# Delta rule, first half turn: another order of the decay, rate and key preparations and of V's transpose

## The chip, the cores and the metric

The kernel runs on all eight NeuronCores of one Trainium2 chip (two dies with four cores each). Each core has five engines with queues of their own: PE (TensorE, the matrix engine), DVE (VectorE), ACT (ScalarE), POOL (GpSimd) and SP (SyncE, which issues transfers). The metric is the device time of the slowest core in microseconds.

## The reference

One layer of a hybrid decoder: an input projection, a state space mixer, an RWKV-7 mixer (the delta rule), an output projection, a convolution FFN and a gated embedding. The change touches the RWKV-7 mixer alone:

```
w = -softplus(-(w0 + tanh(xw) @ w2)) - 0.5;  decay = exp(-exp(w))
a = sigmoid(a0 + xa @ a2)
kk = k * k_k;  kk = kk / max(sqrt(sum(kk * kk)), eps)      # per head of 64
k = k * (1 + (a - 1) * k_a)
# per position t and head:
S = S * w_t + (S @ -kk_t) (kk_t * a_t)^T + v_t k_t^T;   y_t = S r_t
```

It runs over 2048 prompt positions and 64 sample positions with 8 heads of 64.

## The kernel before, in words

Every core goes through the whole prompt, since the state S passes from position to position, but makes outputs for the last 256 positions only. `delta_rule` cuts the prompt into 16 blocks of 128 positions (`TB`), a 17th holds the samples. Block t is a *turn*, and it has two chunks of 64 positions, q = 0 and 1. Turns 0 to 12 need no outputs (*reduced* turns), turns 13 to 15 are *full*.

A chunk is solved with matmuls of 64 by 64 pieces. PE makes the decayed products (AabT, AakT), then the inverse of a triangular matrix by squarings (D2, D4, D8 with sums X2, X3, X4 and their transposes), merges it in two steps (Z32, X32, Z64, X64t), applies it (RH, U), and updates the state (S). V's transpose (Vt) is a product with the identity. Most products are copied from the ring of six PSUM banks by ACT (`copy_out`, lines 2034 and 2039) or masked and summed by DVE (lines 1866 to 1907). The work is staggered: in a *half turn* (t, q) each engine works on the front part of chunk (t, q) and the back part of the chunk before it.

Between these steps stands the preparation of the next block t+1:

- `th` (ACT): tanh of xw, then `w` (PE, lines 2112 and 2113): the low-rank products for w and a, eight matmuls;
- `wt` and `at` (ACT, line 1985): four tanh activations each, on the products for w and for a;
- `kk2` (ACT, line 1976): the four key squares; `ss` (PE, line 2122): their sums per head; `nrm` (ACT, line 1991): the root, with a table load ahead of it;
- `L` (DVE, lines 1818 and 1820): from `wt`, an affine step and a running sum over the chunk, the decay sums;
- `e` (ACT, lines 2002 and 2004): exp of the decay sums, with both signs; in turn 14 and after it waits as well for the r products of POOL (line 1748) of the block before;
- `keys` (POOL, line 1761 on): from `at`.

What decides the order is written out by hand: the lists `PE_HALF`, `DVE_HALF` and `ACT_HALF` hold, for each of the two half turns, the steps in the order in which the engine's queue gets them. Every engine takes its queue in that order, and steps wait on semaphores that count the steps done. A step that comes late so holds up all that stands behind it on its engine. In the second half turn ACT's list begins with the copy of Z32 (line 2034), and PE's X32 needs that copy.

Of the kernel before, what the change touches and what calls it, by code (L numbers as in the profile page):

```python
# [15 lines left out]
D = 1024  # L16
# [69 lines left out]
L = P // GC  # L86
# [944 lines left out]
def dense_tail(nc, ins, outs, u, yb, early, stored):  # L1031
# [21 lines left out]
    with ExitStack() as ctx:  # L1053
# [51 lines left out]
        with nc.Block() as block:  # L1105
# [325 lines left out]

PREP_POOL = ["t", "kp", "rk"]
PREP_DVE = ["ld", "L", "sg", "nmax", "inv", "kkn", "b", "bonus"]
PREP_ACT = ["th", "sx", "wt", "kk2", "at", "e2", "e3", "nrm", "bb", "g"]
PREP_PE = ["w", "a", "ss", "kinv", "bonus", "g"]


# [3 lines left out]

PE_HALF = [("AabT Z32 RH+ X32 AakT D2 RH AqbT Z64 Vt X64t D4 U w D8 S X4 Y+ Y AqkT centred ss squares").split(),
           ("AabT Z32 RH+ X32 AakT D2 RH AqbT Z64 kinv X64t D4 U Vt D8 S X4 spread Y+ Y bonus AqkT g").split()]
DVE_HALF = ["Dt D O X32 Xt32 AakT AqbT Dt2 X64t Dt4 X2 hat_b Dt8 X3 L Sadd X4 Xt S AqkT sg".split(),
            "Dt D O X32 Xt32 inv AakT AqbT Dt2 kkn X64t Dt4 X2 b Dt8 X3 hat_b y_inv Sadd X4 Xt S y_scale y_bonus y_gate bonus AqkT".split()]
ACT_HALF = ["Z32 Bt D2 RH Z64 Kt th D4 U Vt wt D8 kk2 at Y decays e y_centre nrm y_root".split(),
            "Z32 Bt D2 RH Z64 Kt D4 U Vt D8 Y bb g".split()]
WITH_STATE, OPENED = ["RH", "U", "S", "Y"], ["RH", "Y"]  # L1450

# [13 lines left out]
def chunk_order(halves, own, after):  # L1465

    return [[s for s in halves[q] if s in own] + [s for s in halves[1 - q] if s in after] for q in range(2)]


STAGES = chunk_order(PE_HALF, INTRA, OF_BEFORE)  # L1470
DVE_OUT = chunk_order(DVE_HALF, DVE_INTRA, DVE_BEFORE)
ACT_OUT = chunk_order(ACT_HALF, ACT_INTRA, ACT_BEFORE)
COPIED = {"O32t": "O", "O64t": "O", "S": "Sadd"}
# [8 lines left out]
def at(turn, order, name):  # L1482

    early = [s for s in order if s not in STATE_ONLY]
    upto = order.index(name) + 1
    if turn < FULL:
        return turn * len(early) + sum(s not in STATE_ONLY for s in order[:upto])
    return FULL * len(early) + (turn - FULL) * len(order) + upto
# [6 lines left out]
def delta_rule(nc, ins, outs, scratch, home, yb, early, stored):  # L1495

    with ExitStack() as ctx:
        e = Env(nc, ctx, "rw")
# [36 lines left out]
        S = [e.sb(f"S{q}", [P, HP, C]) for q in range(Q)]  # L1535
# [25 lines left out]
        FIRST, SAMPLES = 0, NB  # L1561

        def is_first(t):
            return isinstance(t, int) and t == FIRST
# [40 lines left out]
        def width(t):  # L1605
            return TS if is_samples(t) else TB
# [4 lines left out]
        def v3(buf, W, w=None):  # L1611

            return buf[:, 0:HP * W].rearrange("p (j t) -> p j t", t=W)

        def zv(t, i, n):

            return z[t % 2].rearrange("p (j t) -> p j t", t=TB)[:, i:i + n, 0:width(t)]
# [8 lines left out]
        def chunk_of(t, ap, q):  # L1626
            return ap[:, :, q * C:(q + 1) * C]
# [22 lines left out]
        def chunk_before(t, q):  # L1650

            return (t, 0) if q else (t - 1, 1)
# [8 lines left out]
        for t_, q_ in [(t, q) for t in range(NB + 1) for q in range(Q)]:  # L1661
            for step_ in PE_HALF[q_]:
                name_ = step_.rstrip("+")
# [18 lines left out]
        with nc.Block() as block:  # L1682
            @block.sync
            def _(sp):
                src = scratch["zr"].rearrange("z p t -> p z t")

                def load(t):

                    if t >= 2:
                        sp.wait_ge(prep_pe, at(t - 2, PREP_PE, "a"))  # L1690
                        sp.wait_ge(prep_act, at(t - 2, PREP_ACT, "sx"))
                        sp.wait_ge(prep_dve, at(t - 2, PREP_DVE, "bonus"))
# [23 lines left out]
            def _(pool):  # L1716
# [14 lines left out]
                def hats(t, q):  # L1731
# [4 lines left out]
                    kkn, kp, E2 = (chunk_of(t, v3(B[n], W), q) for n in ("kkn", "kp", "E2"))  # L1736
                    pool.wait_ge(prep_act, at(t, PREP_ACT, "e3"))
                    pool.wait_ge(prep_dve, at(t, PREP_DVE, "kkn"))
# [11 lines left out]
                def keys(s):  # L1750
# [4 lines left out]
                    k, kp, a, t = zv(s, 4, 4), *(v3(B[n], W) for n in ("kp", "a", "t"))  # L1755
                    pool.wait_ge(prep_act, at(s, PREP_ACT, "at"))

# [34 lines left out]
            def _(dve):  # L1792
# [9 lines left out]
                def prepare(s, *steps):  # L1802
# [8 lines left out]
                    def act_did(name):  # L1811
                        dve.wait_ge(prep_act, at(s, PREP_ACT, name))

# [31 lines left out]
                def hat(t, q):  # L1845
# [8 lines left out]

                    dve.wait_ge(prep_act, at(t, PREP_ACT, "e2"))
                    dve.wait_ge(prep_dve, at(t, PREP_DVE, "b"))
# [52 lines left out]
                def finish(t, *steps):  # L1909
# [4 lines left out]
                    def mine(name):  # L1914
                        dve.wait_ge(post_dve, at_end(t, name))

                    for step in steps:
# [6 lines left out]
                        elif step == "dbonus":  # L1924
                            mine("dn")
                            dve.wait_ge(prep_act, at(t, PREP_ACT, "bb"))
                            dve.tensor_tensor(y, y, v3(bonus[t % 2], W), ALU.add).then_inc(post_dve, 1)
# [4 lines left out]
                def half(t, q):  # L1932

                    tb, qb = chunk_before(t, q)
                    for step in DVE_HALF[q]:
                        if not runs(step, t, q):
# [18 lines left out]
            def _(act):  # L1955
# [103 lines left out]
                def half(t, q):  # L2059

                    tb, qb = chunk_before(t, q)
                    for step in ACT_HALF[q]:
                        if not runs(step, t, q):
# [11 lines left out]
                        else:  # L2075
                            prepare(t + 1, step)

                prepare(FIRST, "th", "wt", "kk2", "at", "e", "nrm")
                schedule(half)
                finish(SAMPLES, 0)  # L2080
                finish(SAMPLES, 1)
# [2 lines left out]
            def _(pe):  # L2084
# [4 lines left out]
                def prepare(s, *steps):  # L2089

                    W = width(s)

                    def low_rank(bank_, w, x):
                        for j in range(HP):
                            last = pe.matmul(v3(bank_, W)[:, j, :], w[:, j * P:(j + 1) * P], x, start=True, stop=True)
                        last.then_inc(prep_pe, 1)

                    def dve_did(name):
                        pe.wait_ge(prep_dve, at(s, PREP_DVE, name))

                    def act_did(name):
                        pe.wait_ge(prep_act, at(s, PREP_ACT, name))

                    for step in steps:
                        if step == "w":
                            act_did("th")
                            if not is_first(s):
                                pe.wait_ge(prep_act, at(s - 1, PREP_ACT, "g"))
                                pe.wait_ge(prep_dve, at(s - 1, PREP_DVE, "bonus"))
                            for j in range(HP):  # L2110
                                cols = slice(j * P, (j + 1) * P)
                                last_w = pe.matmul(v3(side[0], W)[:, j], w2[0:HD, cols], B["th"][0:HD, 0:W], start=True, stop=True)
                                last_a = pe.matmul(v3(side[1], W)[:, j], w2[HD:P, cols], zv(s, 12, 1)[HD:P, 0, :], start=True, stop=True)
                            last_w.then_inc(prep_pe, 1)
                            last_a.then_inc(prep_pe, 1)
                        elif step == "ss":
                            act_did("at")
                            if is_full(s - 2):
                                pe.wait_ge(post_act, 2 * full_turns(s - 2) - 1)
                            for j in range(HP):  # L2120
                                for h in HALF:
                                    last = pe.matmul(sum_k[h, 0:W], every4[h, j, h], v3(B["kk2"], W)[h, j], start=(j == 0), stop=(j == HP - 1))
                            last.then_inc(prep_pe, 1)
                        elif step == "kinv":
                            dve_did("inv")
                            for j in range(HP):
                                for h in HALF:
                                    last = pe.matmul(v3(side[1], W)[h, j], spread_k[h, j, h], n8[h, 0:W], start=True, stop=True)
                            last.then_inc(prep_pe, 1)
                        elif step == "g":  # L2130
                            act_did("wt")
                            dve_did("sg")
                            if is_full(s - 2):
                                pe.wait_ge(post_dve, at_end(s - 2, "dn"))
                            low_rank(side[0], g2[:], B["sx"][:, 0:W])
                        elif step == "bonus":
                            dve_did("kkn")
                            pe.wait_ge(prep_pool, at(s, PREP_POOL, "rk"))
                            for j in range(HP):
                                for h in HALF:  # L2140
                                    last = pe.matmul(v3(side[1], W)[h, j], bonus_sum[h, j, h], v3(B["rk"], W)[h, j], start=True, stop=True)
                            last.then_inc(prep_pe, 1)
# [168 lines left out]
                def half(t, q):  # L2311

                    tb, qb = chunk_before(t, q)
                    for step in PE_HALF[q]:
                        if not runs(step, t, q):
# [391 lines left out]
```

## Time and profile before

| what | us |
|---|---|
| median of 3 runs (lowest, highest) | 1210.31 (1207.57, 1220.89) |
| the profiled execution, its time | 1209.56 |
| its span on the slowest core (core 6) | 1207.8 |
| spans of the eight cores | 1197.2 to 1207.8 |
| PE busy in the span | 1070.3 (89%) |
| DVE, ACT, POOL busy | 779.8, 549.6, 351.9 |

The span runs from the first to the last instruction of a core; the time of a run also has what lies around it. The delta rule takes about 465 to 925 us of the span on core 6. A timeline row gives start, length, engine, line, operation, the tiles written and read, the shape and how many instructions the row merges; in brackets is the idle time of the engine ahead of it and what ended it. All rows below are of core 6 unless the group says otherwise.

### The profile page before, as it was taken

To read this page: it belongs to the slowest core of one execution; us is meant where nothing else is said; L and a number is where in the kernel's file an instruction comes from. 1 tells how busy PE (TensorE), PEld (TensorE's weight loads), DVE (VectorE), ACT (ScalarE), POOL (GpSimd) and SP (SyncE) were. 2 spreads that over 40 slices of the span, in tenths; PEclk is the share of its full clock that TensorE was granted. 3 is DMA by queue.
4 is the path that set the end of the run, shared out by engine and by line. 5 is a ranking of instruction groups with operands and counts; after the bars stand their busy time and mean duration, and the time that the engine had idled before them with its cause. 6 is when DMAs were issued, how large, how long until landed. Compare 5 with 4: busy or idle time off the path is not lost. (4 is left out here: it accounts for less than half of the span.)

```text
span 1207.8 us, 33745 instructions; the slowest of 8 cores (1197.2 to 1207.8 us)
## 1 busy us (share of the span) xinstructions
PE 1070.3 (89%) x14354; PEld 1026.4 (85%) x14354; DVE 779.8 (65%) x1550; ACT 549.6 (46%) x1127; POOL 351.9 (29%) x512
## 2 busy tenths in 40 slices
PE   5899799999998376998999989999896799999996
PEld 5899799999987266888888888888885799999996
DVE  5677767944548825766767667765654578886453
ACT  5243233235633245556555665555433454444452
POOL 0002598801965003232322323332210023331000
PEclk9899899999988687999999999999998899999998
DMA  7725552545432610100001000111202545556641
GB/s 206 208 71 129 130 174 94 121 141 149 118 94 71 152 47 2 42 23 23 23 23 42 23 22 24 33 36 31 70 4 64 203 140 177 188 179 191 182 152 37
DMA packets 124966, 115.84 MB, mean 96 GB/s; under 512 B 30464, under 2 KB 111488, under 8 KB 124800
## 3 DMA queue, kind: packets, MB, share of 16 engines
q1 hardware_dynamic: 124816, 113.68, 32.9%
q8 instruction: 114, 1.87, 0.6%
q14 instruction: 36, 0.29, 0.1%
HBM read 95.77 MB, written 16.71 MB: 93 GB/s over the span
## 5 line engine op out<-in xcount | busy, mean ns | idle before, releaser
L1015 PE MATMUL in_pp<-in_x_hi,in_w_hi 128*128 128x416 f32 (+1 forms) x352 | 133.3, 379 | 30.2 <-DVE in_w_lo L815 30.2
L1016 PE MATMUL in_pp<-in_x_lo,in_w_hi 128*128 128x416 f32 (+1 forms) x352 | 126.9, 360 | 0.0
L1017 PE MATMUL in_pp<-in_x_hi,in_w_lo 128*128 128x416 f32 (+1 forms) x352 | 126.5, 359 | 0.0
L1364 PE MATMUL tail_bank<-tail_xn_hi,tail_w_hi 128*128 128x264 f32 (+1 forms) x416 | 120.4, 289 | 0.0
L1364 PE MATMUL tail_bank<-tail_xn_hi,tail_w_lo 128*128 128x264 f32 (+1 forms) x416 | 118.7, 285 | 0.0
L1364 PE MATMUL tail_bank<-tail_xn_lo,tail_w_hi 128*128 128x264 f32 (+1 forms) x416 | 118.6, 285 | 0.0
L2173 PE MATMUL rw_ring<-rw_XD,rw_Dpt 64*64 64x128 f32 (+1 forms) x1584 | 93.5, 256 | 18.8 <-DVE rw_XD L1894 18.2
L2034 ACT COPY rw_XD<-rw_ring 128x256 f32<-128x256 f32 x132 | 48.7, 369 | 122.2 <-PE rw_ring L2173 118.6
L1246 DVE TENSOR_TENSOR tail_w_lo<-early_raw,tail_w_hi 128x1024 fp32r<-128x1024 f32 (+1 forms) x65 | 77.7, 1196 | 35.3 <-ACT tail_w_hi L1169 35.1
L1015 PEld LDWEIGHTS in_pp<-in_x_hi,in_w_hi 128*128 128x128 f32 x352 | 69.5, 197 | 35.1 <-DVE in_w_lo L815 21.6
L2173 PEld LDWEIGHTS rw_ring<-rw_XD,rw_Dpt 64*64 64x64 f32 x1584 | 75.2, 134 | 27.3 <-DVE rw_XD L1894 16.3
L742 ACT ACTIVATE home_zo<-in_zrow,in_rest 128x416 f32<-128x416 f32 (+1 forms) x50 | 31.8, 636 | 137.5 <-issue 79.1
L1866 DVE STREAM_TRANSPOSE rw_Dpt<-rw_XD 128x256 f32<-128x256 f32 x99 | 43.8, 443 | 74.1 <-ACT rw_XD L2034 74.1
L815 DVE TENSOR_TENSOR in_w_lo<-home_raw,in_w_hi 128x1024 fp32r<-128x1024 f32 x38 | 60.5, 1591 | 47.1 <-ACT in_w_hi L709 46.5
L1364 PEld LDWEIGHTS tail_bank<-tail_xn_lo,tail_w_hi 128*128 128x128 f32 x416 | 78.7, 189 | 0.2
L1364 PEld LDWEIGHTS tail_bank<-tail_xn_hi,tail_w_lo 128*128 128x128 f32 x416 | 78.8, 189 | 0.0
L1364 PEld LDWEIGHTS tail_bank<-tail_xn_hi,tail_w_hi 128*128 128x128 f32 x416 | 78.4, 189 | 0.2
L1169 ACT CAST tail_w_hi<-early_raw 128x1024 fp32r<-128x1024 f32 (+1 forms) x65 | 65.6, 1025 | 23.3 <-PE tail_bank L1364 17.7
L1364 PE MATMUL tail_bank<-tail_f_hi,tail_w_hi 128*128 128x264 f32 (+1 forms) x240 | 71.6, 298 | 4.7 <-DVE tail_f_lo L1297 4.7
L1015 PE MATMUL in_pp<-drive_x,in_w_hi 128*128 128x416 f32 x208 | 73.6, 354 | 0.0
L1016 PE MATMUL in_pp<-drive_x,in_w_hi 128*128 128x416 f32 x208 | 72.9, 351 | 0.0
L1017 PE MATMUL in_pp<-drive_x,in_w_lo 128*128 128x416 f32 x208 | 72.2, 347 | 0.0
(414 smaller groups left out, 2951.4 us busy)
## 6 DMA issues: line engine op xcount, KB each, us to landing
home_raw<-in_w_in SPq DMA_DIRECT2D x38, 512.0 KB, 4.5
early_raw<-in_w_gate SPq DMA_DIRECT2D x22, 512.0 KB, 3.6
scratch_zr<-home_zo SPq DMA_DIRECT2D x36, 208.0 KB, 2.4
early_raw<-in_w_down SPq DMA_DIRECT2D x12, 512.0 KB, 4.6
early_raw<-in_w_val SPq DMA_DIRECT2D x11, 512.0 KB, 3.6
tail_raw<-in_w_val SPq DMA_DIRECT2D x11, 512.0 KB, 3.4
home_raw<-scratch_zr SPq DMA_DIRECT2D x7, 576.0 KB, 4.3
rw_z<-scratch_zr SPq DMA_DIRECT2D x6, 576.0 KB, 4.3
```

The source lines that it names most:

```text
L742: act.activation(zo[:, place(i), 0:W], zrow[q % 2][:, 1:1 + W], ACT.Copy, scale=rest[:, z:z + 1]).then_inc(own_ready, 1)
L815: dve.tensor_tensor(w[b % 2][1][:], raw[raw_of(b)], w[b % 2][0][:].bitcast(F32), ALU.subtract).then_inc(w_lo, 1)
L1015: pe.matmul(out, wh[:, k, :], of_slot(xh, x, k), start=(k == 0), stop=False)
L1016: pe.matmul(out, wh[:, k, :], of_slot(xl, x, k), start=False, stop=False)
L1017: mm = pe.matmul(out, wl[:, k, :], of_slot(xh, x, k), start=False, stop=(k == KD - 1))
L1169: act.copy(w[i % NSLOT][0][:, 0:n, :], raw[i % NRAW][:, 0:n, :]).then_inc(w_hi, 1)
L1246: dve.tensor_tensor(lo[:, 0:n, :], raw[i % NRAW][:, 0:n, :], hi[:, 0:n, :].bitcast(F32), ALU.subtract).then_inc(w_lo, 1)
L1364: mm = pe.matmul(out, l, r, start=first and k == 0 and j == 0, stop=last and k == n - 1 and j == 2)
L1866: dve.transpose(out, in_).then_inc(dve_out[q], 1)
L2034: act.copy(M[q]["Dp"], b[:, :, C:] if stage in ("D4", "D8") else b).then_inc(act_out[q], 1)
L2173: last = pe.matmul(out[h, j, :], l[h, j], by, start=alone or (opens and n == 0 and j == 0), stop=alone or (closes and n == len(terms) - 1 ...
```

## The change

Four lists change, one wait and the call for the first block. The diff, cut to its core:

```
-PREP_ACT = ["th", "sx", "wt", "kk2", "at", "e2", "e3", "nrm", "bb", "g"]
+PREP_ACT = ["th", "sx", "at", "kk2", "wt", "e2", "e3", "nrm", "bb", "g"]
...
-ACT_HALF = ["Z32 Bt D2 RH Z64 Kt th D4 U Vt wt D8 kk2 at Y decays e y_centre nrm y_root".split(),
+ACT_HALF = ["Z32 Bt D2 RH Z64 Kt th D4 U at D8 Vt kk2 wt Y decays e y_centre nrm y_root".split(),
...
                         elif step == "ss":
-                            act_did("at")
+                            act_did("kk2")
...
-                prepare(FIRST, "th", "wt", "kk2", "at", "e", "nrm")
+                prepare(FIRST, "th", "at", "kk2", "wt", "e", "nrm")
```

In the first lists of `PE_HALF` and `DVE_HALF` one step each moves: on PE `Vt` from ahead of `X64t` to behind `D8`, on DVE `L` from behind `X3` to behind `Xt`. The second half turns keep their order.

ACT, first half turn of a reduced turn, one piece of the difference (line 2034 is the copy of D8, line 1976 the squares, 2023 `decays`, 2002 the first exp):

```order
 L2039 COPY rw_U<-rw_ring 128x256
-L2039 COPY rw_Vt<-rw_ring 128x256
-L1985 ACTIVATE rw_p_w<-rw_side,home_derived 128x128 x4
-L2034 COPY rw_XD<-rw_ring 128x4x64
+L1985 ACTIVATE rw_p_a<-rw_side,home_derived 128x128 x4
+L2034 COPY rw_XD<-rw_ring 128x4x64
+L2039 COPY rw_Vt<-rw_ring 128x256
 L1976 ACTIVATE rw_p_kk<-home_raw,home_cols 128x128 x4
-L1985 ACTIVATE rw_p_a<-rw_side,home_derived 128x128 x4
+L1985 ACTIVATE rw_p_w<-rw_side,home_derived 128x128 x4
 L2023 COPY rw_pc<-rw_grown 128x8
 L2002 ACTIVATE rw_p_E<-rw_p_L 128x512
```

The tanh groups of w and a have changed places, and V's copy now stands between D8's copy and the squares.

DVE, the same half turn (lines 1818 and 1820 are `L`, 1902 the state's sum, 1898 the sum X4, 1866 its transpose, 1907 the state's decay):

```order
 L1894 TENSOR_TENSOR rw_XD<-rw_ring,rw_XD 128x4x64
-L1818 TENSOR_SCALAR rw_p_w<-rw_p_w 128x512
-L1820 SCALAR_TENSOR_TENSOR rw_p_L<-rw_seg,rw_p_w 128x512
-L1902 TENSOR_TENSOR rw_S<-rw_ring,rw_S 128x256
-L1898 TENSOR_TENSOR rw_XD<-rw_ring,rw_XD 128x4x64
-L1866 STREAM_TRANSPOSE rw_Xt<-rw_XD 128x256
+L1902 TENSOR_TENSOR rw_S<-rw_ring,rw_S 128x256
+L1898 TENSOR_TENSOR rw_XD<-rw_ring,rw_XD 128x4x64
+L1866 STREAM_TRANSPOSE rw_Xt<-rw_XD 128x256
+L1818 TENSOR_SCALAR rw_p_w<-rw_p_w 128x512
+L1820 SCALAR_TENSOR_TENSOR rw_p_L<-rw_seg,rw_p_w 128x512
 L1907 TENSOR_TENSOR rw_S<-rw_S,rw_pc 128x256
```

The decay sums now come three steps later.

PE, from D8 to `ss` in the change (rw_XD,rw_Dpt 64x128 is D8, home_x,home_raw is V's transpose, then the two terms of S, X4 and `ss`):

```order
 L2173 MATMUL rw_ring<-rw_XD,rw_Dpt 64x128 x8
 L2173 MATMUL rw_ring<-home_x,home_raw 64x64 x8
 L2173 MATMUL rw_ring<-rw_U,rw_Bt 64x64 x8
 L2173 MATMUL rw_ring<-rw_Vt,rw_Kt 64x64 x8
 L2173 MATMUL rw_ring<-rw_XD,rw_Dpt 64x64 x8
 L2122 MATMUL rw_side<-rw_p_kk,home_x 64x128 x8
```

V's transpose, which stood ahead of X64t, is now the first product behind D8. The queues of POOL and SP are the same in both kernels.

## Rows read from the trace of the kernel before

**Rows 1.** Busy times by stretch: stretch, its length, PE, PEld, DVE, ACT, POOL, clock, DMA.

```profile
490.00:790.00 300.00, 271.76 (x6655) 257.98 (x6653) 207.01 (x477) 174.23 (x468) 90.97 (x133) 1.00 0.11 29
615.00:640.00 25.00, 22.66 (x563) 21.54 (x561) 17.25 (x41) 14.55 (x39) 7.45 (x11) 1.00 0.10 27
1000.00:1100.00 100.00, 100.00 (x815) 100.00 (x815) 84.58 (x157) 47.00 (x70) 32.35 (x87) 1.00 0.57 182
```

**Rows 2.** Timeline of PE: X32, then X64t, D8, X4, `ss`, AabT, RH+, X32.

```profile
602.22 0.68 PE L2173 MATMUL rw_ring<-rw_XD,rw_Xt 64*64 64x64 f32 x16 [0.49 <-ACT rw_XD L2034]
...
617.13 0.68 PE L2173 MATMUL rw_ring<-rw_Xt,rw_Dpt 64*64 64x64 f32 x16
...
620.17 1.09 PE L2173 MATMUL rw_ring<-rw_XD,rw_Dpt 64*64 64x128 f32 x16
...
622.61 0.68 PE L2173 MATMUL rw_ring<-rw_XD,rw_Dpt 64*64 64x64 f32 x16 [0.42 <-DVE rw_XD L1894]
623.93 1.09 PE L2122 MATMUL rw_side<-rw_p_kk,home_x 64*64 64x128 f32 x16 [0.63 <-ACT rw_p_a L1985]
624.85 1.04 PE L2173 MATMUL rw_ring<-rw_IaT,rw_bT 64*64 64x128 f32 x16
...
626.19 0.63 PE L2173 MATMUL rw_ring<-rw_Vt,rw_AakT 64*64 64x64 f32 x16
627.32 0.68 PE L2173 MATMUL rw_ring<-rw_XD,rw_Xt 64*64 64x64 f32 x16 [0.50 <-ACT rw_XD L2034]
```

**Rows 3.** Timeline of ACT in the same turn: Z64's copy to Z32's copy.

```profile
616.61 0.37 ACT L2039 COPY rw_Dpt<-rw_ring 128x256 f32<-128x256 f32 x1
...
620.27 1.14 ACT L1985 ACTIVATE rw_p_w<-rw_side,home_derived 128x128 f32<-128x128 f32 x4 [0.44 <-PE rw_side L2113]
621.31 0.37 ACT L2034 COPY rw_XD<-rw_ring 128x256 f32<-128x256 f32 x1
621.58 1.28 ACT L1976 ACTIVATE rw_p_kk<-rw_z,home_cols 128x128 f32<-128x128 f32 x4
622.75 1.12 ACT L1985 ACTIVATE rw_p_a<-rw_side,home_derived 128x128 f32<-128x128 f32 x4
...
624.17 0.63 ACT L2002 ACTIVATE rw_p_E<-rw_p_L 128x512 f32<-128x512 f32 x1 [0.21 <-DVE rw_p_L L1820]
...
625.34 1.28 ACT L1991 ACT_TABLE_LOAD   x1
...
626.81 0.37 ACT L2034 COPY rw_XD<-rw_ring 128x256 f32<-128x256 f32 x1
```

**Rows 4.** Timeline of DVE in the same turn: the two steps of the decay sums.

```profile
622.39 0.41 DVE L1818 TENSOR_SCALAR rw_p_w<-rw_p_w 128x512 f32<-128x512 f32 x1
622.83 1.23 DVE L1820 TENSOR_TENSOR_SCAN rw_p_L<-rw_seg,rw_p_w 128x512 f32<-128x512 f32 x1
```

**Rows 5.** Waits of 465 to 815 us: who for whom, total us, times, longest.

```profile
PE rw_ring L2173 <- ACT rw_XD L2034: 6.9, 14, 0.5
...
ACT rw_p_E L2002 <- DVE rw_p_L L1820: 2.8, 14, 0.2
```

**Rows 6.** Timelines of ACT, POOL and PE in turn 14: tanh of a, E; r product; `ss`, squares, AabT, Z32.

```profile
831.98 1.12 ACT L1985 ACTIVATE rw_p_a<-rw_side,home_derived 128x128 f32<-128x128 f32 x4
...
835.34 0.63 ACT L2002 ACTIVATE rw_p_E<-rw_p_L 128x512 f32<-128x512 f32 x1 [0.62 <-DVE rw_p_sx L1829]
...
834.38 0.88 POOL L1748 TENSOR_TENSOR rw_rT<-home_raw,rw_grown 128x256 f32<-128x256 f32 x1 [7.90 <-PE rw_ring L2173]
...
837.61 1.58 PE L2122 MATMUL rw_side<-rw_p_kk,home_x 64*64 64x128 f32 x16 [1.81 <-ACT rw_ysq L2054]
...
841.91 0.66 PE L2173 MATMUL rw_ring<-rw_XD,rw_DO 64*64 64x64 f32 x16
```

**Rows 7.** Busy times by stretch, as in rows 1: core 6, then core 0.

```profile
838.00:840.00 2.00, 2.00 (x25) 2.00 (x22) 0.00 (x0) 1.04 (x2) 1.71 (x2) 0.52 0.00 0
...
820.00:850.00 30.00, 26.51 (x638) 24.24 (x636) 17.88 (x42) 15.75 (x42) 8.72 (x12) 1.00 0.16 32
```

More of the change, by code:

```diff
@@ L1433 @@
 PREP_DVE = ["ld", "L", "sg", "nmax", "inv", "kkn", "b", "bonus"]
-PREP_ACT = ["th", "sx", "wt", "kk2", "at", "e2", "e3", "nrm", "bb", "g"]
+PREP_ACT = ["th", "sx", "at", "kk2", "wt", "e2", "e3", "nrm", "bb", "g"]
 PREP_PE = ["w", "a", "ss", "kinv", "bonus", "g"]
-PE_HALF = [("AabT Z32 RH+ X32 AakT D2 RH AqbT Z64 Vt X64t D4 U w D8 S X4 Y+ Y AqkT centred ss squares").split(),
+PE_HALF = [("AabT Z32 RH+ X32 AakT D2 RH AqbT Z64 X64t D4 U w D8 Vt S X4 Y+ Y AqkT centred ss squares").split(),
            ("AabT Z32 RH+ X32 AakT D2 RH AqbT Z64 kinv X64t D4 U Vt D8 S X4 spread Y+ Y bonus AqkT g").split()]
-DVE_HALF = ["Dt D O X32 Xt32 AakT AqbT Dt2 X64t Dt4 X2 hat_b Dt8 X3 L Sadd X4 Xt S AqkT sg".split(),
+DVE_HALF = ["Dt D O X32 Xt32 AakT AqbT Dt2 X64t Dt4 X2 hat_b Dt8 X3 Sadd X4 Xt L S AqkT sg".split(),
             "Dt D O X32 Xt32 inv AakT AqbT Dt2 kkn X64t Dt4 X2 b Dt8 X3 hat_b y_inv Sadd X4 Xt S y_scale y_bonus y_gate bonus AqkT".split()]
-ACT_HALF = ["Z32 Bt D2 RH Z64 Kt th D4 U Vt wt D8 kk2 at Y decays e y_centre nrm y_root".split(),
+ACT_HALF = ["Z32 Bt D2 RH Z64 Kt th D4 U at D8 Vt kk2 wt Y decays e y_centre nrm y_root".split(),
             "Z32 Bt D2 RH Z64 Kt D4 U Vt D8 Y bb g".split()]
```

## The prediction, made before the changed kernel ran

> **What bounds the kernel now.** I read the page first: PE is busy for 89% of the span, and its chain of waits is mostly matmuls of the tail. All edits lie in the delta rule, so I took the table of busy times by stretch next: in the middle of the rule (490 to 790 us) the clock is full, but PE is busy for only 22.66 of 25.00 us; from 1000 to 1100 us, in the tail, PE is solid [rows 1]. Whatever the rule loses moves the tail back by the same amount.
>
> Then the timelines of one turn, engine by engine. X32 of two second half turns in a row start at 602.22 and 627.32, so a turn takes 25.10 us. PE stands still in it at few places: 0.42 us ahead of X4, 0.63 ahead of `ss` and 0.50 ahead of X32 [rows 2]. The reader should see what the last of these waits for. ScalarE works its list strictly as written: tanh of w, copy of D8, key squares, tanh of a, E, decays, table load, norm, and only then the copy of Z32, which X32 needs [rows 3]. Within this list, E waits for the decay sums of VectorE. They finish at 622.83 + 1.23 = 624.06, because tanh of w was done long before, and E starts at 624.17, only 0.30 us behind the last tanh [rows 3, 4]. So the sums now run beside the key squares and tanh of a. The table of waits says that this is no single case: E waits for the sums 14 times (2.8 us in all), and X32 for the copy of Z32 14 times (6.9 us) [rows 5]. In those 14 turns any later E is a later X32, one for one.
>
> **The change, part by part.** No instruction is added or dropped; I follow one of the 14 turns up to X32.
>
> V's transpose product leaves its place ahead of X64t. That frees nothing there: X64t needs Z64's copy, which runs from 616.61 to 616.98, and starts at 617.13 [rows 2, 3]. D4, U, the two low-rank products and D8 therefore keep their times. Tanh of a takes the place of tanh of w at 620.27 with the same length (1.12 against 1.14), so D8's copy also stays at 621.31 [rows 3].
>
> Behind D8, PE now makes V's product. D8 starts at 620.17 and a product of its shape passes PE in 624.85 - 623.93 = 0.92, so V's starts at 621.09 and ends, with the 0.63 of a product of its own shape (RH+), at 621.72 [rows 2]. Its copy used to run ahead of the low-rank tanh, where ScalarE still had 0.44 idle [rows 3]. Now it starts at 621.77 (D8's own hand-over to ScalarE was 0.05). The squares follow a copy by 621.58 - 621.31 = 0.27, so they start at 622.04, 0.46 later than now. Tanh of w follows the squares by 622.75 - 621.58 = 1.17, at 623.21, and ends 1.12 later, at 624.33 [rows 3].
>
> Only then can VectorE make the decay sums. X3, the state's sum, X4 and Xt, now all ahead of them, are done by then (X4's product ends at 622.61 + 0.68 = 623.29 and its sum and transpose need less than 1 us). The affine step starts at 624.38, the scan 0.44 later and takes 1.23: 626.05 [rows 4]. E follows at 626.16 (hand-over 624.17 - 624.06 = 0.11): **2.0 us later than now**. From E to Z32's copy there are 2.64 us of unchanged work, the table load of 1.28 among it, and 0.51 from there to X32 [rows 2, 3]. X32 comes at 629.31 instead of 627.32.
>
> What the change gives lies ahead of this point. `ss` now waits for the squares (end 623.32) and not for the last tanh, so it starts at 623.38 instead of 623.93, and RH+ ends near 626.27. But PE then stands from 626.27 to 629.31, 3.04 us instead of 0.50 [rows 2]. The half microsecond gained is lost in that stand. Behind X32 everything keeps its distance from X32, so the turn grows by 2.0. Bounds: if V's copy pushed nothing, 1.5; if hand-overs add up, 2.3.
>
> Turns 14 and 15 differ. There the code has E wait for GpSimd's r product too, which ends at 834.38 + 0.88 = 835.26, far behind the sums (E's row names VectorE, but what it names is not among E's waits). With tanh of a beginning at 831.98, tanh of w would end at 831.98 + 1.12 + 0.46 = 833.56 and the sums 0.05 + 0.44 + 1.23 later, 835.28 [rows 4, 6]. That is E's time now; I take nothing for both. The opening ahead of turn 0 goes through the same list once; it can lose between nothing and the 1.67 of the sums [rows 4]. I take 0.8.
>
> **The clock during the new stand.** In turn 14 PE stood for 1.81 us ahead of `ss` on core 6. Behind it the granted clock fell to 0.52 for 838 to 840 us, the 1.2 GHz level, and `ss`, squares and AabT took from 837.61 to 841.91, 4.30 us, where at full clock three products of that shape take 3 x 0.92 = 2.76. That is 1.54 us for one fall. On core 0 the same place passed at 1.00 throughout [rows 2, 6, 7]. So a stand of 1.81 is followed by a fall on one core and not on the other; by that alone half of the 14 turns would pay, 10.8 us. The new stand is 3.04 us, 1.7 times as long, and dense matmuls follow it, so I take a fall in all 14: 14 x 1.54 = 21.6. The bounds are none (0) and two low stretches for each (43).
> The Trainium skill, TensorE: Matmul & The Clock Gate, section HAM oscillation, tells of a loop whose matmuls wait for data in every pass and restart at the low clock each time. By it all 14 turns would pay; core 0 in turn 14 shows a stand that was not punished.
>
> **Sum.** 14 x 2.0 = 28.0, clock 21.6, opening 0.8: 50.4 us on the profiled execution's 1209.56 gives 1260. That execution is 0.75 below the median of 1210.31.
>
> **Rivals.** *The clock holds.* PE kept the full clock from 490 to 790 us through all its short stands, and on core 0 through turn 14 as well [rows 1, 7]. Then only chain and opening count: 1209.6 + 28.8 = 1238.
> *The clock stays low longer.* If each stand costs two low stretches, 1260 + 21.6 = 1282. Against it: the one fall on record cost 1.54 and not 3.1 [rows 6].
> *ScalarE's chain has slack, and PE's gain counts.* If Z32's copy were early enough, the turn would shrink by up to the 0.63 that PE stood ahead of `ss`: 14 x 0.63 = 8.8, 1201. It decides if tanh of w ends 2.6 us earlier than I put it, by 621.7 (X32 then comes 0.63 before its present 627.32). Against it speaks the order on ScalarE: before D8's copy at 621.31 there is room for one group of tanh only, and it is now a's.
> *Only part of the delay shows* (1.5 per turn, no falls): 1209.6 + 21.0 = 1231, the low end.
>
> **How the numbers follow.** Chain and falls: 0.60. Chain without falls, with its smaller variant: 0.20. Longer falls: 0.12. Slack: 0.08. The predicted time is that of the first, 1260; the range 1231 to 1282 holds the first two and part of the third. A measurement of this kernel tells about 1% (12 us) from no change. The slack case lies inside that mostly: same 0.06, faster 0.02; all others are slower, 0.92.
>
> **What would show it.** In the changed profile, E's wait for the decay sums should grow from 0.2 to about 1.7 us in 14 turns, X32's wait for Z32's copy from 0.5 to about 3.0, and a turn from 25.1 to 27.1, or 28.6 with the clock; `ss` should wait for the squares, shortly. The granted clock between 465 and 815 us should fall below 1.00, to about 0.95 (1 - 1.54 / 28.6), if falls come each turn. I am wrong if E does not wait, or if the turn grows by less than 1.5 us. I am wrong on the clock if it stays at 1.00 there.

## The result, and the profile after

| what | before | after |
|---|---|---|
| median time, us (lowest, highest; runs) | 1209.59 (1207.57, 1220.89; 4) | 1252.49 (1251.44, 1256.50; 4) |
| the profiled execution, us | 1209.56 | 1251.74 |
| spans of the eight cores, us | 1197.2 to 1207.8 | 1237.1 to 1249.9 |
| PE busy from 490 to 790 us | 271.76 of 300 | 249.19 of 300 |

The changed kernel is slower: ratio 1.031, 95% interval 1.024 to 1.037. The forecast was 1260, in a range of 1231 to 1282.

All rows of the kernel after are of core 5, its slowest, unless a sentence says otherwise. First the waits of 465 to 815 us (who for whom, total us, times, longest), which answer [rows 5]:

```profile
PE rw_ring L2173 <- ACT rw_XD L2034: 39.4, 12, 3.5
...
ACT rw_p_E L2002 <- DVE rw_p_L L1820: 26.3, 13, 2.8
...
PE rw_ring L2173 <- ACT rw_Dpt L2039: 6.7, 12, 0.6
```

X32 waited for Z32's copy 6.9 us in all before, now 39.4, though the turns are longer and only 12 of them fall into the window, where it held 14; E waited for the decay sums 2.8 us, now 26.3. The third line has no counterpart in the forecast: X64t now waits for Z64's copy, 0.56 us in each turn, since V's product no longer stands in front of it.

One turn on PE, which answers [rows 2]: X32, then D8, V's transpose, `ss`, RH+, and the next X32 with AakT and D2 behind it.

```profile
647.18 0.68 PE L2173 MATMUL rw_ring<-rw_XD,rw_Xt 64*64 64x64 f32 x16 [3.26 <-ACT rw_XD L2034]
...
665.14 1.09 PE L2173 MATMUL rw_ring<-rw_XD,rw_Dpt 64*64 64x128 f32 x16
666.07 0.63 PE L2173 MATMUL rw_ring<-home_x,rw_z 64*64 64x64 f32 x16
...
668.35 1.09 PE L2122 MATMUL rw_side<-rw_p_kk,home_x 64*64 64x128 f32 x16
...
670.61 0.63 PE L2173 MATMUL rw_ring<-rw_Vt,rw_AakT 64*64 64x64 f32 x16
674.50 0.68 PE L2173 MATMUL rw_ring<-rw_XD,rw_Xt 64*64 64x64 f32 x16 [3.26 <-ACT rw_XD L2034]
674.99 1.08 PE L2173 MATMUL rw_ring<-rw_IaT,rw_kT 64*64 64x128 f32 x16
675.87 1.05 PE L2173 MATMUL rw_ring<-rw_XD,rw_DO 64*64 64x64 f32 x16
```

The turn takes 674.50 - 647.18 = 27.32 us where it took 25.10, and the stand ahead of X32 is 3.26 us where it was 0.50. The stands ahead of X4 and `ss` (0.42 and 0.63 before) are gone, and it did not help.

The same turn on ACT (V's copy, squares, tanh of w, E, table load, Z32's copy), which answers [rows 3]:

```profile
666.74 0.37 ACT L2039 COPY rw_Vt<-rw_ring 128x256 f32<-128x256 f32 x1
667.01 1.28 ACT L1976 ACTIVATE rw_p_kk<-home_raw,home_cols 128x128 f32<-128x128 f32 x4
668.20 1.13 ACT L1985 ACTIVATE rw_p_w<-rw_side,home_derived 128x128 f32<-128x128 f32 x4
...
671.36 0.63 ACT L2002 ACTIVATE rw_p_E<-rw_p_L 128x512 f32<-128x512 f32 x1 [1.93 <-DVE rw_p_L L1820]
...
672.52 1.28 ACT L1991 ACT_TABLE_LOAD   x1
...
673.99 0.37 ACT L2034 COPY rw_XD<-rw_ring 128x256 f32<-128x256 f32 x1
```

And the decay sums on DVE, which answer [rows 4], with what POOL does beside them (the keys of the next block: four operations on tanh of a, line 1761, and a product, line 1764):

```profile
669.36 0.62 DVE L1818 TENSOR_SCALAR rw_p_w<-rw_p_w 128x512 f32<-128x512 f32 x1 [0.19 <-ACT rw_p_w L1985]
670.02 1.23 DVE L1820 TENSOR_TENSOR_SCAN rw_p_L<-rw_seg,rw_p_w 128x512 f32<-128x512 f32 x1
...
666.61 1.74 POOL L1761 TENSOR_SCALAR rw_p_t<-rw_p_a,home_derived 128x128 f32<-128x128 f32 x4 [3.87 <-ACT rw_p_a L1985]
668.43 1.27 POOL L1764 TENSOR_TENSOR rw_p_kp<-home_raw,rw_p_t 128x512 f32<-128x512 f32 x1
```

The chain is the one forecast: tanh of w ends at 669.33, the sums follow, E, table load, Z32's copy, X32. One link is longer: the affine step (line 1818) takes 0.62 us where it took 0.41, and it ends 0.28 us after POOL's product does (669.98 against 668.43 + 1.27 = 669.70).

The granted clock (stretch, its length, PE, PEld, DVE, ACT, POOL, clock, DMA), which answers [rows 1] and [rows 7]:

```profile
490.00:790.00 300.00, 249.19 (x5979) 238.10 (x5978) 189.01 (x427) 158.30 (x424) 78.59 (x119) 0.97 0.08 23
...
646.00:651.00 5.00, 3.82 (x101) 3.85 (x103) 2.56 (x6) 2.70 (x8) 0.00 (x0) 1.00 0.01 3
675.00:679.00 4.00, 4.00 (x77) 4.00 (x74) 2.56 (x6) 1.08 (x4) 0.00 (x0) 0.62 0.00 0
...
815.00:819.00 4.00, 3.93 (x71) 3.96 (x73) 2.65 (x6) 0.60 (x3) 0.00 (x0) 0.61 0.00 0
847.00:852.00 5.00, 4.50 (x68) 4.53 (x70) 2.21 (x5) 1.00 (x4) 0.00 (x0) 0.50 0.01 2
```

Behind the stand that ended at 647.18 the clock stayed full; behind the one that ended at 674.50, just as long, it fell, and D2 took 1.05 us where it takes 0.66 at full clock. So a fall does not come in every turn. The last two lines are the openings of the 13th and 14th turn, behind stands of 4.12 and 4.08 us: there the clock fell on all eight cores.

Last the turns that prepare full blocks. In the 12th, POOL makes a third product (line 1767) while DVE scans; in turn 14 its r product (line 1748) starts inside the scan, and E waits for it, which answers [rows 6]:

```profile
809.40 1.33 POOL L1767 TENSOR_TENSOR rw_p_t<-rw_z,rw_p_kp 128x512 f32<-128x512 f32 x1
...
809.64 2.17 DVE L1820 TENSOR_TENSOR_SCAN rw_p_L<-rw_seg,rw_p_w 128x512 f32<-128x512 f32 x1
...
878.27 1.44 POOL L1748 TENSOR_TENSOR rw_rT<-home_raw,rw_grown 128x256 f32<-128x256 f32 x1 [7.81 <-PE rw_ring L2173]
...
878.02 1.23 DVE L1820 TENSOR_TENSOR_SCAN rw_p_L<-rw_seg,rw_p_w 128x512 f32<-128x512 f32 x1
...
879.80 0.63 ACT L2002 ACTIVATE rw_p_E<-rw_p_L 128x512 f32<-128x512 f32 x1 [1.19 <-POOL rw_rT L1748]
```

The scan takes 2.17 us instead of 1.23 and ends 1.08 after POOL's product. In turn 14 it is the other way round: POOL's product takes 1.44 instead of 0.88 and ends 0.46 after the scan. Whichever starts second ends only after the first; since it then needs less than its own length (1.08 of 1.23, 0.46 of 0.88), a part of it had gone before.

The whole difference can be read from the starts of X32. From the first to the last second half turn, core 6 before took 435.8 us and core 5 after 478.0, 42.2 more; the profiled times differ by 1251.74 - 1209.56 = 42.2. (The first of these X32 starts 0.50 later, 477.21 against 476.71, and what comes behind the last is 0.6 shorter; both are small beside the 8 us by which that first start differs among the cores of the kernel before.) It is made of these parts:

| where | us |
|---|---|
| 12 reduced turns, chain: 12 x (27.31 - 25.10) | 26.5 |
| five of them longer than that by 1.5 to 2.8 (28.86, 30.07, 28.80, 28.86, 28.80) | 8.8 |
| two of them longer by 0.3 and 0.95 (the latter with the scan of 2.17; the cause of the former stays open) | 1.2 |
| the 13th turn: 32.43 for 28.25, with a fall of the clock | 4.2 |
| the 14th: 38.42 for 36.95, with a fall in both kernels, at different places; the last two: 0 | 1.5 |

### The profile page after: what moved, and what is told of

It reads as the page before. It is cut to its first block and busy times, and to the rows that moved or that the text cites. A ratio compares the mean times of both kernels' runs of the same rounds, so it can differ in the third digit from the quotient of the medians.

```text
span 1249.9 us, 33731 instructions; the slowest of 8 cores (1237.1 to 1249.9 us)
## 1 busy us (share of the span) xinstructions
PE 1077.5 (86%) x14354; PEld 1036.2 (83%) x14354; DVE 782.9 (63%) x1550; ACT 551.5 (44%) x1127; POOL 350.3 (28%) x512
## 5 line engine op out<-in xcount | busy, mean ns | idle before, releaser
L815 DVE TENSOR_TENSOR in_w_lo<-home_raw,in_w_hi 128x1024 fp32r<-128x1024 f32 x38 | 54.6, 1436 | 53.0 <-ACT in_w_hi L709 52.4
```

The source lines that it names most:

```text
L815: dve.tensor_tensor(w[b % 2][1][:], raw[raw_of(b)], w[b % 2][0][:].bitcast(F32), ALU.subtract).then_inc(w_lo, 1)
```

## Experiments

Two theories stood against each other. *Chain*: what counts is when the sums, and with them E and Z32's copy, are ready. *Slack*: ScalarE's list has room, and what PE saves ahead of X64t, X4 and `ss` counts. Beside these, two questions: does the fall of the clock come from the stand, and does POOL hold up DVE? Each run below stands beside runs of the kernel before on the same chip (1209.0 to 1209.4 us); "turn" is the distance between X32 of two reduced turns in a row where the clock does not fall.

### Each part alone

V's transpose alone, in the kernel before:

```
-PE_HALF = [("AabT Z32 RH+ X32 AakT D2 RH AqbT Z64 Vt X64t D4 U w D8 S X4 Y+ Y AqkT centred ss squares").split(),
+PE_HALF = [("AabT Z32 RH+ X32 AakT D2 RH AqbT Z64 X64t D4 U w D8 Vt S X4 Y+ Y AqkT centred ss squares").split(),
...
-ACT_HALF = ["Z32 Bt D2 RH Z64 Kt th D4 U Vt wt D8 kk2 at Y decays e y_centre nrm y_root".split(),
+ACT_HALF = ["Z32 Bt D2 RH Z64 Kt th D4 U wt D8 Vt kk2 at Y decays e y_centre nrm y_root".split(),
```

> The kernel before with one part of the change alone: V's transpose product behind D8 on TensorE and its copy behind D8's on ScalarE. Chain theory: the copy (0.37 us, a step of 0.46) now stands between D8's copy and the squares, so tanh of a, E and Z32's copy come 0.25 to 0.46 us later and so does X32; 14 turns of 25.10 become 25.35 to 25.55, 1213 to 1217 us. Rival (TensorE has the Vt product off the way to X64t and D8, ScalarE has slack): a turn of 24.7 to 25.0, 1204 to 1208 us.

Measured: 1213.17 us, ratio 1.0031 (1.0019 to 1.0043). X32 on PE, core 4:

```profile
626.79 0.68 PE L2173 MATMUL rw_ring<-rw_XD,rw_Xt 64*64 64x64 f32 x16 [0.46 <-ACT rw_XD L2034]
...
652.33 0.68 PE L2173 MATMUL rw_ring<-rw_XD,rw_Xt 64*64 64x64 f32 x16 [0.46 <-ACT rw_XD L2034]
```

The turn is 25.54, 0.44 more: the copy's step of 0.46 is passed on to X32 and nothing is gained in front of X64t.

The late sums alone, in the kernel before:

```
-DVE_HALF = ["Dt D O X32 Xt32 AakT AqbT Dt2 X64t Dt4 X2 hat_b Dt8 X3 L Sadd X4 Xt S AqkT sg".split(),
+DVE_HALF = ["Dt D O X32 Xt32 AakT AqbT Dt2 X64t Dt4 X2 hat_b Dt8 X3 Sadd X4 Xt L S AqkT sg".split(),
```

> The kernel before with one part alone: VectorE makes the decay sums (ld and the scan) behind the transpose Xt and no longer behind X3. Chain theory: X4 and Xt come 1.2 us earlier, but ld starts at about 624.2 where it was 622.39, so E at about 625.9 (was 624.17) and Z32's copy at 628.5; TensorE's stand ahead of X32 grows from 0.50 to about 2.2 us, the turn from 25.1 to about 26.8: 1231 to 1236 us, more if the granted clock falls behind that stand. Rival (the sums had slack in front of E, or X4 earlier gives the time back): turn 25.1 or less, 1203 to 1211 us.

Measured: 1240.05 us, ratio 1.0254 (1.0236 to 1.0271). X32 on PE, then the scan on DVE and POOL's four first operations for the keys, core 5:

```profile
644.39 0.68 PE L2173 MATMUL rw_ring<-rw_XD,rw_Xt 64*64 64x64 f32 x16 [2.29 <-ACT rw_XD L2034]
...
671.29 0.68 PE L2173 MATMUL rw_ring<-rw_XD,rw_Xt 64*64 64x64 f32 x16 [2.29 <-ACT rw_XD L2034]
...
639.85 1.28 DVE L1820 TENSOR_TENSOR_SCAN rw_p_L<-rw_seg,rw_p_w 128x512 f32<-128x512 f32 x1
...
639.33 3.15 POOL L1761 TENSOR_SCALAR rw_p_t<-rw_p_a,home_derived 128x128 f32<-128x128 f32 x4 [6.28 <-ACT rw_p_a L1985]
```

The turn is 671.29 - 644.39 = 26.90, so this part alone costs 1.80 a turn; that X4 and Xt now come ahead of the sums gains nothing. The time lies above the first figures expected because four of the twelve turns on each core are longer still, by 1.4 to 1.6 us, where the clock fell. POOL's four operations, 1.90 us in most turns before and 1.74 after, take 3.15 here, since the scan runs in their middle.

ScalarE's order alone, with V's transpose and the sums in their old places (`PREP_ACT`, the wait of `ss` and the call for the first block change as in the whole change):

```
-ACT_HALF = ["Z32 Bt D2 RH Z64 Kt th D4 U Vt wt D8 kk2 at Y decays e y_centre nrm y_root".split(),
+ACT_HALF = ["Z32 Bt D2 RH Z64 Kt th D4 U Vt at D8 kk2 wt Y decays e y_centre nrm y_root".split(),
```

> The kernel before with one part alone: ScalarE makes tanh of a and the squares ahead of tanh of w; Vt and the decay sums stay in their places. Chain theory: ld now waits for tanh of w (ends about 623.9 in the old turn, ld was at 622.39), and X4 and Xt stand behind the scan on VectorE: E about 1.5 us later, Z32's product also later; turn 26.4 to 26.8, 1228 to 1235 us. Rival (TensorE's wait of 0.63 ahead of ss was what counted, it is gone): turn 24.5 to 24.9, 1202 to 1207 us.

Measured: 1270.19 us, ratio 1.0499 (1.0483 to 1.0515), slower than the whole change. Where the clock holds, the turn is 27.30 (cores 5 to 7 have one such turn each); all others of the first eleven are 28.5 to 30.1, and the granted clock of 490 to 790 us is 0.91. The affine step on DVE takes 1.06 us, because POOL's product runs, core 0:

```profile
648.70 1.06 DVE L1818 TENSOR_SCALAR rw_p_w<-rw_p_w 128x512 f32<-128x512 f32 x1 [1.44 <-ACT rw_p_w L1985]
...
648.21 1.27 POOL L1764 TENSOR_TENSOR rw_p_kp<-rw_z,rw_p_t 128x512 f32<-128x512 f32 x1
...
651.72 0.68 PE L2173 MATMUL rw_ring<-rw_XD,rw_DO 64*64 64x64 f32 x16 [1.88 <-DVE rw_XD L1898]
...
654.28 1.12 PE L2173 MATMUL rw_ring<-rw_XD,rw_Xt 64*64 64x64 f32 x16 [1.41 <-ACT rw_XD L2034]
```

With the sums ahead of X4 on DVE, X4 is late as well, and PE stands twice, 1.88 us ahead of Z32 and 1.41 ahead of X32. Given tanh of w last, moving the sums behind Xt was the better of the two places: it leaves one stand. Tanh of w coming last is enough for the whole cost of a turn (2.20 of 2.21), though the late sums alone, with tanh of w early, cost 1.80 as well.

The change without V's part:

```
-PE_HALF = [("AabT Z32 RH+ X32 AakT D2 RH AqbT Z64 X64t D4 U w D8 Vt S X4 Y+ Y AqkT centred ss squares").split(),
+PE_HALF = [("AabT Z32 RH+ X32 AakT D2 RH AqbT Z64 Vt X64t D4 U w D8 S X4 Y+ Y AqkT centred ss squares").split(),
...
-ACT_HALF = ["Z32 Bt D2 RH Z64 Kt th D4 U at D8 Vt kk2 wt Y decays e y_centre nrm y_root".split(),
+ACT_HALF = ["Z32 Bt D2 RH Z64 Kt th D4 U Vt at D8 kk2 wt Y decays e y_centre nrm y_root".split(),
```

> The changed kernel with V's transpose put back to its old place on both engines; ScalarE's order and the late sums stay. Naive chain (the prediction's term of 0.46 for the copy): tanh of w ends 0.46 earlier, so the sums, E and X32 do: turn 27.31 to 26.85, about 1245 us. Contention theory: ld cannot end earlier than now, since Xt ahead of it ends only 0.2 before it starts and GpSimd's product kp of 1.27 us, which follows tanh of a, holds ld up until 669.7 of the turn in either case: turn 27.15 to 27.31, 1249 to 1253 us.

Measured: 1251.54 us, ratio to the kernel before 1.0343 (1.0328 to 1.0359), and the turn is again 27.31. The affine step and POOL's product on core 6:

```profile
641.78 0.81 DVE L1818 TENSOR_SCALAR rw_p_w<-rw_p_w 128x512 f32<-128x512 f32 x1
...
641.03 1.27 POOL L1764 TENSOR_TENSOR rw_p_kp<-rw_z,rw_p_t 128x512 f32<-128x512 f32 x1
```

The affine step starts earlier, but it again ends 0.29 us behind POOL's product (642.59 against 642.30), which keeps its place. So V's copy, 0.44 us by itself, costs nothing inside the whole change.

### The clock

The changed kernel with other work in PE's stand, products that the reference lacks and whose results nothing uses (the added lines make line 2173 line 2179):

```
-           ("AabT Z32 RH+ X32 AakT D2 RH AqbT Z64 kinv X64t D4 U Vt D8 S X4 spread Y+ Y bonus AqkT g").split()]
+           ("AabT Z32 RH+ fill X32 AakT D2 RH AqbT Z64 kinv X64t D4 U Vt D8 S X4 spread Y+ Y bonus AqkT g").split()]
...
+                        elif step == "fill":
+                            act_did("wt")
+                            for n in range(4 * (not is_full(s))):
+                                for j in range(HP):
+                                    for h in HALF:
+                                        pe.matmul(v3(side[0], W)[h, j, 0:C], M[0]["AakT"][h, j], M[0]["Vt"][h, j], start=True, stop=True)
```

> The changed kernel, with four extra products of 16 matmuls of 64x64 (about 0.5 us each, into a PSUM bank that nothing reads) on TensorE between RH+ and X32 in the turns that prepare a reduced turn, where the trace after shows a stand of 3.26 us; the extra products are work that the reference lacks, no result uses them. If the longer turns (28.8 and 30.1 beside 27.31) come of the clock falling behind that stand: every filled turn takes 27.31, the granted clock of this stretch is 1.00, and the time is that of a core without a fall, 1235 to 1240 us. Rival (the longer turns come of something else, a transfer or another engine): they stay, 1250 to 1255 us.

Measured: 1247.43 us, ratio 1.0315 (1.0296 to 1.0333). The added products, X32, and the clock of the middle, core 5:

```profile
501.42 2.03 PE L2129 MATMUL rw_side<-rw_Vt,rw_AakT 64*64 64x64 f32 x64
504.85 0.68 PE L2179 MATMUL rw_ring<-rw_XD,rw_Xt 64*64 64x64 f32 x16 [1.40 <-ACT rw_XD L2034]
```

```profile
490.00:790.00 300.00, 269.15 (x6855) 257.69 (x6852) 193.63 (x440) 160.03 (x429) 79.38 (x121) 1.00 0.10 26
```

The stand is 1.40 where it was 3.26, X32 comes no earlier, and every one of the first eleven turns on all eight cores takes 27.29 to 27.34, but for the one that took 27.6 after as well. The clock is 1.00. So the longer turns did come from the clock, and the clock from the stand. The whole gains less than expected, 5 us and not 12 to 17: on core 5 the falls of the twelve turns had cost 8.8 us, and the 13th and 14th turn, which were not filled, are longer there (33.39 and 39.22, 32.43 and 38.42 after).

### POOL and DVE

GpSimd's keys behind its first inverse:

```
                     hats(t, 1)
-                    keys(t + 1)
                     first_inverse(t, 1)
+                    keys(t + 1)
                     hats(t + 1, 0)
```

> The changed kernel with GpSimd's keys of the next turn behind its first inverse of the second chunk, so that its two-operand products of 1.27 and 1.33 us no longer run beside VectorE's ld and scan. Contention theory: ld 0.41 us again (0.62 after), the scan 1.23 us again in the turns that prepare full ones (2.17 after); turn 27.31 to 27.10, the 13th turn 28.25 to 27.1, the 14th 32.4 to about 31.4: 4 to 5 us less, 1246 to 1249 us. Rival (ld and scan are long for another reason): turns as in the changed kernel, 1251 to 1254 us. Rival (the product kp now holds up X32's addition or the reciprocal on VectorE): the turn longer than 27.31, over 1254 us.

Measured: 1248.95 us, ratio 1.0331 (1.0315 to 1.0347). The sums and the clamp of the norms on DVE, X32 and kinv on PE, POOL's product, core 5:

```profile
555.12 0.43 DVE L1818 TENSOR_SCALAR rw_p_w<-rw_p_w 128x512 f32<-128x512 f32 x1 [0.18 <-ACT rw_p_w L1985]
...
560.78 0.42 DVE L1898 TENSOR_TENSOR rw_XD<-rw_ring,rw_XD 128x256 f32<-128x256 f32 x1 [2.27 <-PE rw_ring L2173]
...
561.61 0.46 DVE L1824 TENSOR_SCALAR rw_n<-rw_n 128x128 f32<-128x128 f32 x1
...
560.07 0.68 PE L2173 MATMUL rw_ring<-rw_XD,rw_Xt 64*64 64x64 f32 x16 [3.06 <-ACT rw_XD L2034]
...
560.72 1.27 POOL L1764 TENSOR_TENSOR rw_p_kp<-home_raw,rw_p_t 128x512 f32<-128x512 f32 x1
```

The affine step is short again, and the stand is 3.06, 0.20 less, as expected. But the product now meets the clamp (line 1824), which takes 0.46 instead of 0.18 and ends with the product, and kinv comes that much later: the turn is 27.39, not 27.10. The 12th and 13th turn are 27.5 and 30.1 to 31.3, where they were 28.3 and 32.4. So POOL's products account for 0.8 us of the 12th turn. Of the 13th they account for about 1.15, not 2.3: on the two cores with 31.3 (2 and 4) the clock fell behind the stand that opens it, as on all cores after, and on the six with 30.1 it held at 1.00; the 1.1 between them is the price of that fall. The theory of contention stands; that a reduced turn would get shorter by it does not.

X32's sum (560.78, line 1898) ran beside the product at its usual 0.42: it reads one of its inputs from PSUM. The Trainium skill, SBUF — State Buffer, section Who interferes with whom, states that VectorE and GpSimd share one pair of ports under an exclusive lock held for a whole instruction, and that VectorE needs it with two SBUF inputs or in its 2-port modes. The scan, with two SBUF inputs, fits that (2.17 us beside the product), and so does the sum, which did not wait. The affine step and the clamp have one input tensor each; that section lists `tensor_scalar`, their operation, among those that can enter a 2-port mode, and no row here shows in which mode they ran.

### Out of the chain

The norm behind Z32's copy:

```
-ACT_HALF = ["Z32 Bt D2 RH Z64 Kt th D4 U at D8 Vt kk2 wt Y decays e y_centre nrm y_root".split(),
-            "Z32 Bt D2 RH Z64 Kt D4 U Vt D8 Y bb g".split()]
+ACT_HALF = ["Z32 Bt D2 RH Z64 Kt th D4 U at D8 Vt kk2 wt Y decays e y_centre y_root".split(),
+            "Z32 nrm Bt D2 RH Z64 Kt D4 U Vt D8 Y bb g".split()]
```

> The changed kernel with ScalarE's square root of the key norms (and so the load of its function table, 1.28 us) behind Z32's copy. Chain theory: Z32's copy at 672.5 of the shown turn (was 673.99), the stand ahead of X32 3.26 to about 1.75, turn 27.31 to about 25.8: 14 x 1.5 = 21 us less, and fewer falls of the clock: 1224 to 1233 us. Rival (the load then holds up Bt, D2 and the product kinv by as much): 1248 to 1253 us.

Measured: 1224.42 us, ratio 1.0132 (1.0116 to 1.0148). Turn 25.71, core 0:

```profile
499.77 0.63 ACT L2002 ACTIVATE rw_p_E<-rw_p_L 128x512 f32<-128x512 f32 x1 [1.94 <-DVE rw_p_L L1820]
...
500.82 0.35 ACT L2034 COPY rw_XD<-rw_ring 128x256 f32<-128x256 f32 x1
501.19 1.28 ACT L1991 ACT_TABLE_LOAD   x1
...
501.32 0.68 PE L2173 MATMUL rw_ring<-rw_XD,rw_Xt 64*64 64x64 f32 x16 [1.67 <-ACT rw_XD L2034]
```

E waits as long as before, and still the turn is 1.60 shorter: the load and the norm lay in the chain to Z32's copy with their whole length. At most one of the twelve turns is longer by a fall (27.27 on core 0, 27.26 on core 5, none elsewhere).

E itself out of the way:

```
-PREP_ACT = ["th", "sx", "at", "kk2", "wt", "e2", "e3", "nrm", "bb", "g"]
+PREP_ACT = ["th", "sx", "at", "kk2", "wt", "nrm", "e2", "e3", "bb", "g"]
...
-ACT_HALF = ["Z32 Bt D2 RH Z64 Kt th D4 U at D8 Vt kk2 wt Y decays e y_centre nrm y_root".split(),
-            "Z32 Bt D2 RH Z64 Kt D4 U Vt D8 Y bb g".split()]
+ACT_HALF = ["Z32 Bt D2 RH Z64 Kt th D4 U at D8 Vt kk2 wt Y decays y_centre nrm y_root".split(),
+            "Z32 Bt D2 RH Z64 e Kt D4 U Vt D8 Y bb g".split()]
...
-                prepare(FIRST, "th", "at", "kk2", "wt", "e", "nrm")
+                prepare(FIRST, "th", "at", "kk2", "wt", "nrm", "e")
```

> The changed kernel with E and the late decays moved out of the way: ScalarE takes the norms' square root in the idle time before E, then the copies Z32, Bt, D2, RH and Z64, and only then E (first needed by GpSimd's hats some 8 us later). Chain theory: Z32's copy then waits for its product alone, the stand of 3.26 us ahead of X32 is gone, and TensorE's waits ahead of ss (0.63) and X4 (0.42) of the kernel before are gone too: a turn of 24.0 to 24.3 us, 14 x 0.9 less than before: 1193 to 1201 us. Rival (E's place is only exchanged for another wait, of the hats for E or of Kt's copy): a turn of 25.1 or more, 1208 to 1225 us.

Measured: 1208.46 us, ratio to the kernel before 0.9993 (0.9983 to 1.0003). The turn is 24.95. X32 and kinv on PE, core 5, then U in a full turn:

```profile
650.52 0.68 PE L2173 MATMUL rw_ring<-rw_XD,rw_Xt 64*64 64x64 f32 x16 [0.17 <-ACT rw_XD L2034]
...
654.01 1.09 PE L2128 MATMUL rw_side<-rw_n,home_zo 64*64 64x128 f32 x16 [0.54 <-DVE rw_n L1826]
...
847.05 0.68 PE L2173 MATMUL rw_ring<-rw_RH,rw_Xt 64*64 64x64 f32 x16 [0.97 <-ACT rw_Kt L2039]
```

The stand of 3.26 is down to 0.17 and the loss is gone, but the gain that was expected failed. Two waits show where it went. X32 came early enough to find VectorE busy: the sums now lie ahead of Dt, D, O and X32's sum there, and the inverse of the norms came late for kinv (the next run moves it). And E ahead of Kt's copy made U wait in the full turns.

Both moved once more, from that kernel:

```
-            "Dt D O X32 Xt32 inv AakT AqbT Dt2 kkn X64t Dt4 X2 b Dt8 X3 hat_b y_inv Sadd X4 Xt S y_scale y_bonus y_gate bonus AqkT".split()]
+            "Dt D O X32 inv Xt32 AakT AqbT Dt2 kkn X64t Dt4 X2 b Dt8 X3 hat_b y_inv Sadd X4 Xt S y_scale y_bonus y_gate bonus AqkT".split()]
...
-            "Z32 Bt D2 RH Z64 e Kt D4 U Vt D8 Y bb g".split()]
+            "Z32 e Bt D2 RH Z64 Kt D4 U Vt D8 Y bb g".split()]
```

> The kernel nrm_ahead (a reduced turn of 24.95 us, where 24.0 to 24.3 had been expected) with two moves: E and the late decays stand directly behind Z32's copy on ScalarE, where its trace shows 1.76 us of idle time, and no longer ahead of Kt's and D4's copies; and VectorE clamps and inverts the norms ahead of the transpose Xt32, since the product kinv waits 0.54 us for the inverse. If those waits are what is left: kinv 0.45 us earlier, a turn of 24.4 to 24.6, the last three turns about 1.5 us shorter together: 1197 to 1203 us. Rival (E's new place holds up Bt, D2, RH and Z64's copy, and X64t waits for it): a turn of 24.95 or more, 1205 to 1212 us.

Measured: 1202.73 us, ratio to the kernel before 0.9947 (0.9934 to 0.9960), the fastest of all. The turn is 24.59, 0.51 below the kernel before, and kinv no longer waits. With E, the table load and the norm no longer between the late sums and Z32's copy, and the inverse moved, the loss is gone and half a per cent is gained. That the change's order earns this gain is not shown: the old order with the same moves was not run.

## Why the prediction held, and where not

**The place and the mechanism.** E's wait for the sums, X32's for Z32's copy, and the stand are where they were forecast, and filling, moving or removing links of that chain moved the time as a chain does. The slack rival is excluded: the two waits of PE that went away (0.42 and 0.63) bought nothing, and every single part made the kernel slower.

**The turn: forecast 2.0 more, measured 2.21.** The forecast had E wait 1.7 and X32 3.04; E waits 1.93 and X32 3.26. The missing 0.2 is the affine step, priced at 0.41 from [rows 4] and measured at 0.62. The step that failed is "the scan 0.44 later": it took the durations of the kernel before, where POOL started its keys behind the sums. Tanh of a now comes first, so POOL starts them 19.43 us into the turn (666.61 - 647.18) where it started 21.83 us into it (624.05 - 602.22), and its product meets the sums. The prediction followed the moved tanh into ACT's queue and not to POOL, which works from it. With POOL's keys later, the wait was 1.75 and the stand 3.06, what had been forecast.

**V's copy: its 0.46 is real alone (0.44) and nothing in the sum.** The term was right for one part and wrong as an addend: without it DVE's affine step starts earlier, but still ends with POOL's product, and the turn is 27.31 again.

**The clock: a fall in all 14 turns was wrong.** Most falls cost what was priced, 1.54: 28.86 - 27.31 = 1.55; one of five on core 5 cost 2.76. But on the slowest core only five of the first twelve turns paid, with 8.8 us where 21.6 were taken for all 14; over all cores 28 of 96 turns, one on core 7 and five on cores 2, 5 and 6. Behind the longer stands that open the 13th and 14th turn (4.12 and 4.08) all sixteen fell. The ground for pricing was thin as well: the prediction looked at two cores behind the stand of 1.81 and took one in two, but `ss` ran at the low clock on six of the eight (1.58 to 1.97 us, where it took 1.09 on cores 0 and 7). The clock from 465 to 815 us is 0.97, not 0.95. The argument "1.7 times as long, and dense matmuls follow it" does not decide it: the same stand of 3.26 ended with and without a fall. The loop of the Trainium skill, TensorE: Matmul & The Clock Gate, section HAM oscillation, waits about 3 to 5 us for data in every pass and restarts low each time. The trace agrees only in part: 68 of these 96 turns did not restart low. What decides between two equal turns was not tried.

**Turns 13 to 15.** The 13th lost 4.2 and the 14th 1.5, where the forecast had the ordinary share and nothing. Of the 13th, about 1.15 us is POOL's third product against the scan and 1.1 the fall at its opening, by the cores of the run with later keys. In turn 14 the forecast held that E's time would not move. It moved by 3.1 us from X32 (879.80 - 847.50 = 32.30 against 835.34 - 806.18 = 29.16): the r product started 2.57 later in the turn, behind the fall at its opening, and took 0.56 longer behind the scan. That only 1.5 was lost is luck: the fall of 1.54 that the kernel before had behind its stand ahead of `ss` did not come, though that stand grew from 1.81 to 2.38.

So the chain gave 28.7 (12 turns of 2.21 and as much in the 13th) for 28.0, the falls of the twelve turns 8.8 for 21.6, and some 4.7 us were not foreseen, of contention and of the 13th and 14th turn's clock: 42.2 us in place of 50.4. The 0.8 for the opening can't be read: it is less than the cores differ by. The median lies 7.5 us below the forecast; too many falls and the parts left out partly cancel, so that the number is nearer than the working behind it.

## What to carry to other kernels

Before a step is moved later in an in-order queue, follow it to the next engine's last wait, and list what stands between: here 2.64 us of unrelated work on ScalarE, with a table load, stood between the late result and the copy that TensorE needed, and with that work and the norms' inverse moved, the same order was 0.51 us a turn faster than the kernel before, where it had been 2.21 slower. Follow a step that is moved earlier as well: whoever was waiting for it starts earlier, and may meet work that it never ran beside. Costs of parts measured alone do not add: 0.44 and 1.80 alone, with a third part of 2.20, made 2.21 together.

## What was not expected of the hardware

VectorE and GpSimd held each other up: a scan of 1.23 us took 2.17 beside a product of 1.33, an affine step of 0.41 took 1.06 beside one of 1.27, and four operations on GpSimd of 1.74 together took 3.15 beside a scan. Sums on VectorE that read PSUM were not held up.

The granted clock fell behind some stands and not behind others of the same length, on the same core, 27.31 us apart; with two shorter stands per turn (1.88 and 1.41) it fell in nearly every turn, and with one of 1.40, behind the added products, in none. The length of the stand alone does not order the falls. Behind the stands of 3.26 us and the one of 3.55 on each core it was low in 28 of 96 turns, behind those of 2.29 (2.37) in the run with late sums in 32 of 96. With the norm behind Z32's copy it was low behind none of 88 stands of 1.7, two of the eight of 1.95, and all eight of 2.52 that open the 13th turn. In the kernel after, it was low behind all sixteen of 4.12 and 4.08.
